# Attention values of four heads side by side ahead of the heads, column sums of squares in two float32r products, large tiles at multiples of 2048 bytes

**Trace summary.** How to read it: one execution, slowest core, us unless ns; L and a number is a source line. 1 busy time by engine, 2 the same in 40 slices (tenths; PEclk the granted TensorE clock), 3 DMA queues, 4 the chain that set the end, 5 groups by cost and what they waited for, 6 DMA issues and landing times.

```text
span 1589.7 us, 21230 instructions
## 1 busy us (share of the span) xinstructions
PE 1546.0 (97%) x7380; PEld 1268.6 (80%) x7380; DVE 724.4 (46%) x1320; ACT 569.1 (36%) x1027; POOL 94.8 (6%) x166
## 2 busy tenths in 40 slices
PE   5999999899999999999999999999999999999997
PEld 2777887688888888888888888888887788888886
DVE  6626565654353453452552542543533544533332
ACT  4336566533333332333332432333333322222222
POOL 3000000000000000100000000000011110100000
PEclk8999999999999999999999999999999999999999
DMA  5222323221331321322322223313234544362222
GB/s 208 97 96 80 133 106 125 100 93 54 114 110 66 132 106 66 132 79 99 125 77 100 100 79 106 119 53 115 82 114 154 182 145 156 134 238 106 91 94 106
DMA packets 32390, 177.67 MB, mean 112 GB/s; under 512 B 4896, under 2 KB 4896, under 8 KB 16496
## 3 DMA queue, kind: packets, MB, share of 16 engines
q1 hardware_dynamic: 19872, 134.09, 23.8%
q0 software_dynamic: 12496, 43.30, 7.5%
HBM read 156.37 MB, written 21.00 MB: 112 GB/s over the span
## 4 chain that ended last, share of the span: by engine, by line
PE 94%; DVE 3%; DMA 1%; ACT 1%; issue 0%; SPq 0%; POOL 0%; DVEq 0%; ACTq 0%; POOLq 0%
PE bank L233 23%; PE bank L235 23%; PE bank L234 22%; PE bank L1414 4%; PE bank L1413 4%; PE bank L1415 4%; PE bank L1196 3%; PE bank L1186 3%; PE bank L1204 1%; PE bank L1348 1%; PE bank L1205 1%; PE bank L1133 1%; DMA slots<-in_xt 1%; DVE slots L712 1%; DVE h_lo L717 1%; DMA o_in<-o_scratch 1%
## 5 line engine op out<-in xcount | busy, mean ns | idle before, releaser
L233 PE MATMUL bank<-h_hi,w_hi 128*128 128x512 f32 x1520 | 633.0, 416 | 14.5 <-DVE h_lo L717 8.7
L235 PE MATMUL bank<-h_hi,w_lo 128*128 128x512 f32 x1520 | 596.9, 393 | 0.0
L234 PE MATMUL bank<-h_lo,w_hi 128*128 128x512 f32 x1520 | 595.7, 392 | 0.0
L225 DVE TENSOR_TENSOR w_lo<-w_raw,w_hi 128x512 fp32r<-128x512 f32 x468 | 306.1, 686 | 205.2 <-ACT w_hi L218 205.2
L233 PEld LDWEIGHTS bank<-h_hi,w_hi 128*128 128x128 f32 x1520 | 287.8, 189 | 84.1 <-issue 12.4
L234 PEld LDWEIGHTS bank<-h_lo,w_hi 128*128 128x128 f32 x1520 | 288.1, 190 | 64.1 <-issue 9.7
L235 PEld LDWEIGHTS bank<-h_hi,w_lo 128*128 128x128 f32 x1520 | 287.1, 189 | 63.4
L218 ACT CAST w_hi<-w_raw 128x512 fp32r<-128x512 f32 x476 | 271.9, 618 | 89.0 <-PE bank L1415 86.6
L884 DVE COPY_PREDICATED slots<-lmask,bank 128x512 f32<-128x512 uint8 x48 | 35.1, 731 | 157.2 <-issue 157.2
L1413 PE MATMUL bank<-w_hi,m_hi 128*128 128x512 f32 x256 | 99.6, 389 | 0.0
L1414 PE MATMUL bank<-w_lo,m_hi 128*128 128x512 f32 x256 | 99.6, 389 | 0.0
(11 more groups left out here) (197 smaller groups left out, 1395.9 us busy)
## 6 DMA issues: line engine op xcount, KB each, us to landing
w_raw<-in_stream SPq DMA_DIRECT2D x119, 1024.0 KB, 4.8
gate_scratch<-slots POOLq DMA_DIRECT2D x32, 256.0 KB, 4.4
gate_in<-gate_scratch POOLq DMA_DIRECT2D x32, 256.0 KB, 2.9
slots<-in_xt SPq DMA_DIRECT2D x8, 512.0 KB, 11.2
qk_scratch<-slots POOLq DMA_DIRECT2D x16, 256.0 KB, 2.3
slots<-qk_scratch POOLq DMA_DIRECT2D x16, 256.0 KB, 2.9
slots<-gb_scratch POOLq DMA_DIRECT2D x16, 256.0 KB, 4.5
o_scratch<-slots POOLq DMA_DIRECT2D x16, 256.0 KB, 2.5
```

The costliest lines, as they stand in the source:

```text
L225: on.tensor_tensor(w_lo[b][:, sl], w_raw[b][:, sl], w_hi[b][:, sl].bitcast(F32), ALU.subtract).then_inc(lo_done, 1)
L233: nc.tensor.matmul(dst, a_hi, b_hi, start=start, stop=False)
L234: nc.tensor.matmul(dst, a_hi, b_lo, start=False, stop=False)
L235: return nc.tensor.matmul(dst, a_lo, b_hi, start=False, stop=stop)
```

**Old kernel.**

| | us |
|---|---|
| time, median of two runs | 1593.21 |
| the profiled execution's own time | 1591.29 |
| its span | 1589.7 |
| TensorE (PE) busy | 1546.0 (97%) |
| VectorE (DVE) busy | 724.4 (46%) |
| ScalarE (ACT) busy | 569.1 (36%) |
| 32 records of the sum of squares of q and k (L1133) | 17.4 busy |
| 16 records of that of the outputs (L1375) | 8.2 busy |
| 192 products of the values (L1294 to L1296) | 53.1 busy |
| time that TensorE waited, all waits of the view of waits | 34.2 |

**Computes.**

```python
q_a = l2_norm(q_a.reshape(b, s, GDN_HEADS, GDN_DK)) * (GDN_DK ** -0.5)
k_a = l2_norm(k_a.reshape(b, s, GDN_HEADS, GDN_DK))
...
o_a = gated_delta_rule_chunked(q_a, k_a, v_a, g_log, beta)
o_a = rms_norm(o_a, gdn_norm_w) * jax.nn.silu(z_a.reshape(b, s, GDN_HEADS, GDN_DV))
...
kv = (rms_norm(c_kv, kv_norm_w) @ w_ukv).reshape(b, s, MLA_HEADS, MLA_NOPE + MLA_V)
k_nope, v_b = jnp.split(kv, [MLA_NOPE], axis=-1)
...
o_b = causal_block_attention(q_full, k_full, v_b, 1.0 / math.sqrt(MLA_QK))
```

**Patch.** The values of all heads get a tile of their own, T_V, between the tiles of q and k and the heads. It is gathered from the heads' tiles in HBM by two DMAs, in pieces of 512 bytes. TensorE computes four heads side by side: for each group of four heads and each 128 tokens six products of 512 columns, 48 in all. ScalarE evicts the eight results, GpSimd's queue stores them to HBM, and each head loads its values back. The tile of the up projections in a head is loaded and split only to column 1408 (UP_W). Each sum of squares is now made from squares that ScalarE rounds to float32r and VectorE completes with a low part, by two float32r products with float32r ones. The norm's factor of q and k is put between the next tile's first quarters, the sum behind the fourth dense quarter instead of the third. The weight tiles and all that lie behind them start at a multiple of 2048 bytes, where they started at a multiple of 1024 before; the constants move behind them.

```diff
+UP_W = Q_RANK // P * 256 + 256 + P
...
+T_V = T_QK + 2 * NH
+T_HEAD = T_V + 1
...
-        const = place("const", [P, N_CONST], F32)
-        param = place("param", [P, N_PARAM], F32)
-        lmask = place("lmask", [P, 7, P], U8, 1)
-        gball = place("gball", [P, NH, 8], F32)
         rec_t = place("rec", [P, 3 * P + 64], F32)
-
-        at[0] = (at[0] + 1023) // 1024 * 1024
+        at[0] = (at[0] + 2047) // 2048 * 2048
...
+        slots_off = at[0]
         slots = place("slots", [P, n_slots, SEQ], F32)
+        sq_hi = place("sq_hi", [P, SEQ], F32R, offset=slots_off + 10 * SEQ * 4)
+        sq_lo = place("sq_lo", [P, SEQ], F32R, offset=slots_off + 11 * SEQ * 4)
+        const = place("const", [P, N_CONST], F32)
+        param = place("param", [P, N_PARAM], F32)
+        lmask = place("lmask", [P, 7, P], U8, 1)
+        gball = place("gball", [P, NH, 8], F32)
+        ones_r = place("ones_r", [P, P], F32R)
...
+        v_ev = [slot(n) for n in (26, 27, 28, 13)]
...
+        def width(base_t, j):
+            return UP_W if base_t == T_HEAD and j == 1 else TILE
+
         def load_tile(sp, base_t, per, i, j):
             b, t = tile_of(base_t, per, i, j)
+            n = width(base_t, j)
             sp.wait_ge(lo_done, i * 4 * per + 4 * (base_t + j - 1)) if base_t + j >= 2 else None
-            sp.dma_start(w_raw[b][:], stream[t]).then_inc(raw_in[b], 16)
+            t = t - 1 if base_t >= T_HEAD else t
+            src = stream[t, :, 0:n] if isinstance(t, int) else stream[bass.ds(t, 1), :, 0:n].rearrange("a p n -> (a p) n")
+            sp.dma_start(w_raw[b][:, 0:n], src).then_inc(raw_in[b], 16)
+
+        def load_v_tile(sp):
+            sp.wait_ge(lo_done, 4 * (T_V - 1))
+            up_tiles = stream[T_HEAD:T_HEAD + HEAD_TILES * (NH - 1) + 1:HEAD_TILES, :, :]
+            for k in range(CK):
+                c0 = (4 + k) * 256 + P
+                sp.wait_ge(v_in, 16 * k) if k else None
+                sp.dma_start(w_raw[T_V % 2][:, k * NH * P:(k + 1) * NH * P].rearrange("p (h n) -> p h n", h=NH),
+                             up_tiles[:, :, c0:c0 + P].rearrange("h p n -> p h n"))\
+                    .then_inc(v_in if k < CK - 1 else raw_in[T_V % 2], 16)
...
-            sl = slice(q * QT, (q + 1) * QT)
+            qt = width(base_t, j) // 4
+            sl = slice(q * qt, (q + 1) * qt)
...
-            with pool.Fori(1, NH) as i:
+            with pool.Fori(1, NH - 1) as i:
                 store_qk(i)
+
+            def store_v(n):
+                pool.wait_ge(vup_s, n + 1)
+                g, c = n // 4, n % 4
+                pool.dma_start(v_dram[4 * g:4 * g + 4, :, c * P:(c + 1) * P].rearrange("h p n -> p h n"),
+                               v_ev[n % 4].rearrange("p (h n) -> p h n", h=4)).then_inc(v_stored[n % 4], 16)
+
+            def load_v(i):
+                pool.dma_start(v_tok, v_dram[i]).then_inc(vt_in.sem, 16)
+
+            for n in range(4):
+                store_v(n)
+            store_qk(NH - 1)
+            for n in range(4, 8):
+                store_v(n)
+            for n in range(4):
+                pool.wait_ge(v_stored[n], 32)
+            load_v(0)
...
+                pool.wait_ge(pv_p.sem, pv_p.at(i, 1))
+                load_v(i + 1)
...
             def square(i, j):
                 act.wait_ge(cvs_done, i * 2 + (j + 1))
                 nc.scalar.activation(cv_q[j], cv_s[j], ACT.Square).then_inc(cvq_done, 1)
+                act.wait_ge(cvq_done, i * 2 + (j + 1))
+                act.wait_ge(cvsum_done, i * 2 + j) if not (isinstance(i, int) and i * 2 + j == 0) else None
+                nc.scalar.copy(sq_hi[:], cv_q[j]).then_inc(sqhi_done, 1)
...
-            def qk_turn(i, last=False):
+            def qk_turn(i):
 
                 for j in range(2):
                     def hi(*qs):
-                        if not (last and j == 1):
-                            for q in qs:
-                                split_hi(act, T_QK, 2, i, j + 2, q)
-                    hi(0, 1)
+                        for q in qs:
+                            split_hi(act, T_QK, 2, i, j + 2, q)
+                    hi(0)
+                    if not (isinstance(i, int) and i * 2 + j == 0):
+                        norm_factor(i * 2 + (j - 1), 1 - j)
+                    hi(1)
                     silu_tanh(i, j)
                     hi(2)
                     square(i, j)
                     hi(3)
-                    norm_factor(i * 2 + j, j)
 
             qk_turn(0)
-            with act.Fori(1, NH - 1) as i:
+            with act.Fori(1, NH) as i:
                 qk_turn(i)
-            qk_turn(NH - 1, True)
+
+            def v_copy(n):
+                act.wait_ge(vup_p, n + 1) if n < 7 else dense_ready(act, T_V, 2, 0, 0)
+                if n >= 4:
+                    act.wait_ge(v_stored[n % 4], 16)
+                nc.scalar.copy(v_ev[n % 4], (a0, a1)[n % 2][:]).then_inc(vup_s, 1)
+
+            for n in range(5):
+                v_copy(n)
+            norm_factor(2 * NH - 1, 1)
+            for n in range(5, 8):
+                v_copy(n)
...
+                        for n in range(3):
+                            act.wait_ge(v_stored[n], 32)
...
-                dense_ready(act, T_HEAD, HEAD_TILES, i, 1)
-                nc.scalar.copy(v_tok, a1[:]).then_inc(vt_s.sem, 1)
...
                 nc.scalar.activation(o_sq, o_bank[:], ACT.Square).then_inc(osq_s.sem, 1)
+                act.wait_ge(osq_s.sem, osq_s.at(i, 1))
+                nc.scalar.copy(sq_hi[:], o_sq).then_inc(osqh_s.sem, 1)
...
+            def square_low(i, j):
+                dve.wait_ge(sqhi_done, i * 2 + (j + 1))
+                nc.vector.tensor_tensor(sq_lo[:], cv_q[j], sq_hi[:].bitcast(F32), ALU.subtract).then_inc(sqlo_done, 1)
...
                     qk_silu(i, j)
-                    lo(2, 3)
+                    lo(2)
+                    square_low(i, j)
+                    lo(3)
...
-                lo(8, 0, 1)
+                lo(8, 0)
+                w(osqh_s, 1)
+                nc.vector.tensor_tensor(sq_lo[:], o_sq, sq_hi[:].bitcast(F32), ALU.subtract).then_inc(osql_s.sem, 1)
+                lo(8, 1)
...
             def qk_sum(i, j):
 
-                pe.wait_ge(cvq_done, i * 2 + (j + 1))
-
                 if not (isinstance(i, int) and i == 0 and j == 0):
                     pe.wait_ge(cvln_done, i * 2 + j)
-                mm(misc[:], ones, cv_q[j], start=True, stop=True).then_inc(cvsum_done, 1)
+                pe.wait_ge(sqlo_done, i * 2 + (j + 1))
+                mm(misc[:], ones_r[:], sq_hi[:], start=True, stop=False)
+                mm(misc[:], ones_r[:], sq_lo[:], start=False, stop=True).then_inc(cvsum_done, 1)
...
-                if q == 2:
+                if q == 3:
                     qk_sum(0, 0)
...
-            qk_sum(NH - 1, 1)
+            vb = T_V % 2
+            split_wait(pe, T_V, 2, 0, 0, 3)
+            pe.wait_ge(krope_done, 1)
+            for n in range(8):
+                g, c = n // 4, n % 4
+                dst, tok = (a0, a1)[n % 2], slice(c * P, (c + 1) * P)
+                if n >= 2:
+                    pe.wait_ge(vup_s, n - 1)
+                for k in range(CK):
+                    sl = slice((2 * k + g) * SEQ, (2 * k + g + 1) * SEQ)
+                    mm(dst[:], c_hi[:, CQ + k, tok], w_hi[vb][:, sl], start=k == 0, stop=False)
+                    mm(dst[:], c_hi[:, CQ + k, tok], w_lo[vb][:, sl], start=False, stop=False)
+                    ins = mm(dst[:], c_lo[:, CQ + k, tok], w_hi[vb][:, sl], start=False, stop=k == CK - 1)
+                ins.then_inc(vup_p, 1) if n < 7 else ins.then_inc(dense_done, 4)
+                if n == 5:
+                    qk_sum(NH - 1, 1)
...
-                level_y(2)
+                level_y(2, 4)
                 w(qx_s, 1)
-                for c in range(NCH):
-                    for k in range(CK):
-                        sl, tok = slice(1024 + 256 * k + P, 1024 + 256 * k + 2 * P), slice(c * P, (c + 1) * P)
-                        mm(chunk(a1, c), c_hi[:, CQ + k, tok], w_hi[ub][:, sl], start=k == 0, stop=False)
-                        mm(chunk(a1, c), c_lo[:, CQ + k, tok], w_hi[ub][:, sl], start=False, stop=False)
-                        ins = mm(chunk(a1, c), c_hi[:, CQ + k, tok], w_lo[ub][:, sl], start=False, stop=k == CK - 1)
-                    if c == NCH - 1:
-                        ins.then_inc(dense_done, 4)
...
-                w(vt_s, 1)
...
+                w(vt_in, 16)
                 for n in range(NCH):
                     ins = mm(a0[:, n * P:SEQ], chunk(v_tok, n), p_t[:, n, n * P:SEQ], start=n == 0, stop=n == NCH - 1)
...
-                w(osq_s, 1)
-                mm(misc[:], ones, o_sq, start=True, stop=True).then_inc(on_p.sem, 1)
+                w(osql_s, 1)
+                mm(misc[:], ones_r[:], sq_hi[:], start=True, stop=False)
+                mm(misc[:], ones_r[:], sq_lo[:], start=False, stop=True).then_inc(on_p.sem, 1)
```

(47 more changed lines are left out.)

**Effect.** The kernel now needs 1.0% less time.

The changed kernel took 1577.06 us (median of two runs, 1576.19 and 1577.92) against 1593.21 us: a ratio of 0.9899, 95% interval 0.9856 to 0.9941, so it is faster by 1.0% (0.6 to 1.4%). The forecast was 1572 us, with a range of 1548 to 1584: of a gain forecast at some 21 us 16.2 came.

The account below looks back on a forecast made before the run. The prediction took TensorE, busy for 97% of the span, to bound the kernel: 1593.2 - 10.7 (values) - 9.8 (sums of squares), about 1572 us, 8 in 10 between 1548 and 1584.

Parts of the forecast that it names:

- the values save 10.7 us net of their own products: Heads: values' 2.71 us per head, 21.7 us in eight, replaced by 48 wide products of 11.0 us; 10.7 us saved.
- a sum of squares falls from 0.87 to 0.46 us: TensorE's queue: two float32r products replace one float32 sum, 0.46 us against 0.87; 9.8 us saved over 24 sums.
- ScalarE and VectorE have room in the heads: Shorter up tile and extra roundings fall on ScalarE and VectorE, which have room; no time booked.
- the stretch ahead of the heads costs nothing beyond the products that move there: Ahead of the heads: new waits of about 4 and 3 us set against old idling and low clock; nothing booked.
- the prediction's slower way: Strongest way to a slower time: 2.71 us uncovered in eight heads, gathered tile 12 us late; 1596 us. Over 2% slower: 0.03.
- The chance given to the addresses: Wide products' 0.23 us step shortens by 0.01, giving 50 us over some 5,300; most of the 0.22 for over 2% faster.

**Why the prediction was right, and which term it missed.**

**The main cause.** TensorE is busy for 97% of the span in both kernels, and the change takes work off its queue: the kernel went from 1593.21 to 1577.06 us. In the heads the values took 24 products of 128 columns at 0.11 us a step, 2.71 us a head; now 48 products of 512 columns at 0.23 us do the work of all heads. A head takes 3.20 us less (112.60 to 109.40). From the first head's first product to the first output product the kernel went from 1080.5 to 1054.5 us: 21.7 of the 26.0 are the values, 3.3 the heads' eight sums. The remaining 1.0 wasn't traced. The q/k tiles took 5.3 us less, by their sums. What the values give net is less, since their 48 products (11.0 us) and new waits stand ahead of the heads, and that stretch grew from 12.6 to 29.0 us.

**That the values save 10.7 us net of their own products: right, and why.** A product of 128 columns took a step of 0.11 us, one of 512 columns 0.23: a quarter of the work for half of the time, each with a weight load of its own. The change needs 48 loads where there were 192. The Trainium skill, "TensorE: Matmul & The Clock Gate", section "LDWEIGHTS (loading the stationary operand)", gives a load as its columns / 1.2 ns, by which 128 columns take an estimated 107 ns. The step of 0.11 us in this trace agrees with it; that the load sets the step is not shown, since the records of the loads are 0.19 us long and overlap. With the sums back in float32, and the roundings, the new order and the addresses left as changed, the kernel took 1587.06 us against 1593.59 in the same series: 6.5 us are left of the 10.7. The new waits and the low clock ahead of the heads, priced below at 5.3 us, take the rest within the noise.

**That a sum of squares falls from 0.87 to 0.46 us, 9.8 us over 24: right.** With the float32 sums put back alone, the kernel took 1587.06 us, against 1577.06. The prediction didn't see that the q/k part depends on the change's order. In the profiled execution of the kernel before with the new sums alone, still behind the third dense quarter of a tile, a sum waited for the low part of its squares, and a q/k tile took 11.73 us against 11.78; in the changed kernel, with the sum behind the fourth quarter, it took 11.36. A later place for the sum makes room for two more steps (ScalarE's rounding, VectorE's subtraction). The change also moved the norm's factor on ScalarE, and no run moved one without the other.

**That ScalarE and VectorE have room in the heads: right.** The gain in the heads came whole, and with the up tile at its full width again the stretch from the heads to the output projection took 1054.4 us against 1054.5.

**That the stretch ahead of the heads costs nothing beyond the products that move there: wrong, and the term that was mis-sized.** The prediction saw two waits coming, about 4 us for the first eviction of the values (ScalarE's copy of a result out of its bank) and about 3 for the last group, set them off against the old waits of 5.24 and 1.81 us and a drop of the clock, and booked nothing. Both were there, 2.59 and 2.76 us. Two things were left out of the sum. First, the tile of the values, gathered in pieces of 512 bytes, came late: the first of its two DMAs took 8.0 us and the second, behind it and beside the next tile's load, 11.6, where a whole tile of twice the bytes of one of them takes 4.8. So ScalarE idled 9.64 us and the last q/k sum but one made TensorE wait 3.58. A tile some 12 us late stood only in the prediction's slower way, which adds up to 1594.4 without it and was put at 1596, so 1.6 us for it; the run with a whole tile puts it at 3.4. Second, no price was put on the new waits' effect on the clock: from 312.81 to 318.53 and from 321.61 to 325.60 there are 23 steps at 0.42 us on average instead of 0.23, which cost 4.4 us, against 1.7 before. The prediction amounts to 12.6 us as before, 11.0 for the products and 0.1 for sums that move or shrink, 23.7 in all for this stretch, and it took 29.0. Of the 5.3 over, 1.9 are waits (8.93 against 7.05), 2.7 the low clock, and 0.7 small gaps.

Two runs show this. With the tile stored whole and loaded in one DMA the kernel took 1573.67 us and the stretch 25.0. With the tile whole and ScalarE's evictions moved ahead of the last square and the last norm's factor, it took 1565.91 us, the stretch 17.7, and the granted clock stayed at 1.00. So on top of the whole tile the order of the evictions brings more than the tile's load did (7.3 us against 4.0 of the stretch); with the old order most of what the faster load saved in waits came back as a wait for an eviction (5.28 us in place of 2.59). The new order with the gathered tile wasn't run. Part of what it brings is a buffer: in the changed kernel ScalarE's fifth eviction waited 2.06 us for the store of the first result, whose buffer it writes again, and the last norm's factor and three evictions stood behind it; with the new order that wait is gone.

The Trainium skill, "DMA: Bandwidth & Descriptors", section "Why small descriptors are slow (HBM only)", puts an overhead of about three cycles on every packet; an estimate from that page for 512 bytes in beats of 32 is 19 cycles for 16. The trace agrees in direction only: half the bytes in pieces of 512 took 1.7 times as long as a whole tile, 3.3 times as long per byte. Whether the rest lies in the stride between the heads' tiles in HBM wasn't tried.

**The chance given to the addresses: it didn't come in.** With the tiles back at 1024 bytes past a multiple of 2048 the dense step is 0.227 us, as before, and the kernel took 1579.46 us, within the noise of the changed kernel. A difference of 0.05 us in each q/k tile and each head, 1.2 us in all, is the most that the trace leaves to them.

**The strongest way to a slower time,** 2.71 us of latency uncovered in every head, didn't occur: in neither kernel does TensorE wait within the heads, but for the 1.81 us before the very first product of before.

The forecast, 1572 us (its terms add up to 1572.7), was 5 us low, and the stretch ahead of the heads accounts for it. In the profiled executions 1.5 us more were lost before the q/k tiles, and some 1.5 by a clock of 0.91 between 130 and 150 us, while the heads gave 1.0 more than forecast. The low clock there varies between executions: of the eight kernels' profiled executions, six showed 1.00.

**What to carry to other kernels.**

Where TensorE sets the time, count steps, not columns: narrow products that each load weights of their own (0.11 us for 128 columns here, 0.23 for 512) gain from being put side by side over heads, even if the results take a way through HBM. Work moved into a gap brings its evictions with it: place them in the evicting engine's program ahead of whatever waits for something later, and look when their buffers come free, or the gap comes back, and with it a time at the low clock (here 4.4 us beside 8.9 us of waits). When a cheaper product needs an operand prepared in more steps, look whether its place in the queue has to move as well.

**What the runs showed of the hardware.**

- A wait of 2.5 us, ahead of the second q/k tile, left the granted clock at 1.00 in six profiled executions and at 0.91 and 0.83 between 130 and 150 us in two (the changed kernel, and the kernel before with the new sums alone), with the same wait in each. The low clock behind such a wait is not fixed by the program, so differences of 1 to 3 us between single executions shouldn't be explained by the change.
- A wait of 0.98 us and one of 1.30 left the clock full, and so did one of 2.76; 3.58 and 5.28 were followed by steps of 0.43 us, and so was one of 2.59 that came 3 us behind such steps.
- Half a tile in pieces of 512 bytes took 8.0 us alone and 11.6 us beside another load, a whole tile 4.8 us.
- 1024 bytes more or less in the operands' addresses left the dense step at 0.227 us and the time within the noise.
